# Squares for the norm behind an output projection, taken between its last weight units, and two gain vectors computed earlier

### What does this kernel compute?

```python
    mix = jnp.concatenate([attn, ssm], axis=-1) @ w_out[l]
    x = x + gate_m * mix
    h = rms_norm(x, norm_ffn_g[l]) * (1.0 + scale_f) + shift_f
    x = x + gate_f * conv_ffn(h, w_up[l], conv_ffn_w[l], conv_ffn_b[l], w_down[l])
```

### What was edited?

The 16 squares behind the first output projection are split by chunk. ScalarE squares the four tiles of chunk 0 after the cast of the projection's last unit, those of chunk 1 after the cast of the up projection's first unit, those of chunk 2 after the cast of its second unit, and those of chunk 3 when VectorE has added that chunk. TensorE sums four tiles after each of the four units of the last chunk, into bank 0, which that chunk does not use; before the first four it waits until chunk 2 has left its banks. The sums and their order are the same. Besides, in both blocks VectorE computes the norm's scale vector (`gains_of`: a bias add and a multiply on small tiles) ahead of the variance instead of after the reciprocal.

```diff
-            def chunk(u0, e0, n0, kind, n_all=UNITS, i0=0):
+            def chunk(u0, e0, n0, kind, n_all=UNITS, i0=0, after=None):
                 def body(c, par_):
...
                         last.then_inc(units_used, 1)
+                        if after is not None:
+                            after(i)
                 return body
...
             stat(3)
-            chunk_runs(pe, 0, 4, OUT1, chunk(U_OUT1, OUT1, N_ATT, "cols", N_F1))
-            stat(4)
+            chunk_runs(pe, 0, 3, OUT1, chunk(U_OUT1, OUT1, N_ATT, "cols", N_F1))
+
+            def sums_between(i):
+                if i == 0:
+                    pe.wait_ge(act_evac, OUT1 + 5)
+                    pe.wait_ge(dve_evac, OUT1 + 5)
+                stat(4, range(4 * i, 4 * i + 4))
+            chunk(U_OUT1, OUT1, N_ATT, "cols", N_F1, after=sums_between)(3, (OUT1 + 3) % 2)
             chunk_runs(pe, 0, FFN_A, UP1A, chunk(U_UP1A, UP1A, N_F1, "cols"))
...
-            def skip_evac(u0):
-                def f(c, par_):
-                    act.nop().then_inc(act_evac, 1)
-                return (f, none, none)
-
...
-            stream(U_OUT1, OUT1, 0, 4, skip_evac(U_OUT1), U_UP1A)
-            act.wait_ge(dve_evac, UP1A + 2)
-            stat(4, xs, N_F1)
+            def mix_squares(c):
+
+                act.wait_ge(n_lo, N_F1)
+                act.wait_ge(dve_evac, OUT1 + 3 + c)
+                for k in range(4 * c, 4 * c + 4):
+                    q = sq_base[4] + k
+                    act.wait_ge(sq_used, q - 3)
+                    A(tmp[:, q % 4], xs[k], ACT.Square).then_inc(sq_ready, 1)
+
+            hi(0, 2, U_OUT1)
+            hi(0, 3, U_OUT1)
+            for c in range(1, 4):
+                hi(c, 0, U_OUT1)
+                hi(c, 1, U_OUT1)
+                chunk_done(c - 1, U_OUT1)
+                act.nop().then_inc(act_evac, 1)
+                hi(c, 2, U_OUT1)
+                hi(c, 3, U_OUT1)
+            mix_squares(0)
+            hi(0, 0, U_UP1A)
+            mix_squares(1)
+            hi(0, 1, U_UP1A)
+            mix_squares(2)
+            chunk_done(3, U_OUT1)
+            act.nop().then_inc(act_evac, 1)
+            mix_squares(3)
             root(4)
...
             dve.wait_ge(dve_evac, UP1A + 2)
+            gains = gains_of(SCALE_F, "ffn_g")
             var(4, D)
             inverse(4)
-            norm(N_F1, 4, xs, gains_of(SCALE_F, "ffn_g"), [mod[:, SHIFT_F + k:SHIFT_F + k + 1] for k in range(KT)], 0)
+            norm(N_F1, 4, xs, gains, [mod[:, SHIFT_F + k:SHIFT_F + k + 1] for k in range(KT)], 0)
...
+            gains = gains_of(MODS + SCALE_F, "ffn_g2")
             var(7, D, 7)
             inverse(7)
-            norm(N_F2, 7, xs, gains_of(MODS + SCALE_F, "ffn_g2"),
+            norm(N_F2, 7, xs, gains,
                  [mod[:, MODS + SHIFT_F + k:MODS + SHIFT_F + k + 1] for k in range(KT)], 0)
```

### What does the profiler show before the change?

One profiled execution on the slowest core, in us unless ns is written; L12 is line 12 of the kernel. 1 busy time (PEld: TensorE's weight loads), 2 busy tenths in 40 slices (PEclk: granted clock), 3 DMA queues, 4 the chain that ended last, 5 costly groups with the idle time before them and its releaser, 6 DMA issues.

```text
span 2678.8 us, 51419 instructions
## 1 busy us (share of the span) xinstructions
PE 2479.5 (93%) x21636; PEld 2402.8 (90%) x21636; DVE 1873.9 (70%) x2215; ACT 1114.1 (42%) x1179; POOL 96.7 (4%) x184
## 2 busy tenths in 40 slices
PE   4899977999999999999979998999999999999997
PEld 4899747989999999999879887888999999999997
DVE  6988878777777767777668666667877544555544
ACT  3344323355543334443343345433554533344432
POOL 0020000000000000000000000000000000000000
PEclk8999968999999999999989999989999999999999
DMA  8988825957776877777748322216576445455442
GB/s 363 421 313 333 310 79 208 357 189 282 269 295 260 340 265 281 278 272 294 270 180 327 116 102 94 92 65 252 215 272 250 179 167 188 173 178 183 173 174 109
DMA packets 87914, 613.56 MB, mean 229 GB/s; under 512 B 9576, under 2 KB 13168, under 8 KB 14320
## 3 DMA queue, kind: packets, MB, share of 16 engines
q1 hardware_dynamic: 64608, 442.95, 44.2%
q0 software_dynamic: 23184, 168.83, 16.7%
HBM read 607.54 MB, written 4.21 MB: 228 GB/s over the span
## 4 chain that ended last, share of the span: by engine, by line
PE 82%; DVE 12%; ACT 3%; issue 2%; DMA 1%; SPq 0%; DVEq 0%; ACTq 0%
PE ps L693 24%; PE ps L694 24%; PE ps L695 24%; DVE first_raw L1493 2%; PE ps L690 2%; DVE w_lo L1481 2%; DMA first_raw<-in_ada_stream 1%; PE ps L579 1%; PE ps L826 1%; ACT w_hi L1020 1%; DVE rstd L1512 1%; PE ps L473 1%; DVE tmp L1520 1%; DVE xbc L1625 1%; PE ps L723 1%
## 5 line engine op out<-in xcount | busy, mean ns | idle before, releaser
L693 PE MATMUL ps<-h_hi,w_hi 128*128 128x256 f32 x4480 | 1287.0, 287 | 78.3 <-DVE h_lo L1606 33.7
L694 PE MATMUL ps<-h_lo,w_hi 128*128 128x256 f32 x4480 | 1278.1, 285 | 0.0
L695 PE MATMUL ps<-h_hi,w_lo 128*128 128x256 f32 x4480 | 1277.3, 285 | 0.0
L693 PEld LDWEIGHTS ps<-h_hi,w_hi 128*128 128x128 f32 x4480 | 870.4, 194 | 87.5 <-DVE h_lo L1606 35.8
L1477 DVE TENSOR_TENSOR w_lo<-w_raw,w_hi 128x2048 fp32r<-128x2048 f32 x307 | 701.6, 2288 | 337.5 <-ACT w_hi L1014 337.4
L1014 ACT CAST w_hi<-w_raw 128x2048 fp32r<-128x2048 f32 x306 | 582.4, 1908 | 726.7 <-DMA w_raw<-in_w_stream 718.9
L694 PEld LDWEIGHTS ps<-h_lo,w_hi 128*128 128x128 f32 x4480 | 871.0, 194 | 0.4
L695 PEld LDWEIGHTS ps<-h_hi,w_lo 128*128 128x128 f32 x4480 | 870.6, 194 | 0.0
L693 PE MATMUL ps<-hid_hi,w_hi 128*128 (+1 forms) x1408 | 397.4, 282 | 21.8 <-issue 21.8
L694 PE MATMUL ps<-hid_lo,w_hi 128*128 (+1 forms) x1408 | 397.5, 282 | 0.0
L695 PE MATMUL ps<-hid_hi,w_lo 128*128 (+1 forms) x1408 | 397.0, 282 | 0.0
(11 more groups left out here) (333 smaller groups left out, 1521.7 us busy)
## 6 DMA issues: line engine op xcount, KB each, us to landing
w_raw<-in_w_stream SPq DMA_DIRECT2D x376, 1024.0 KB, 4.9
ada_raw<-in_ada_stream POOLq DMA_DIRECT2D x160, 1024.0 KB, 7.1
first_raw<-in_ada_stream SPq DMA_DIRECT2D x32, 1024.0 KB, 10.1
x<-in_x_t SPq DMA_DIRECT2D x1, 2048.0 KB, 10.1
x_kept<-x SPq DMA_DIRECT2D x1, 2048.0 KB, 7.3
out_t<-x SPq DMA_DIRECT2D x4, 512.0 KB, 2.7
ada_c<-in_c SPq DMA_DIRECT2D x1, 1024.0 KB, 4.8
ada_c<-in_c POOLq DMA_DIRECT2D x1, 1024.0 KB, 5.0
```

Source lines behind the costliest of these rows:

```text
L693: mm(o, hi, r_hi, start=first, stop=False, **kw)
L694: mm(o, hi, r_lo, start=False, stop=False, **kw)
L695: return mm(o, lo, r_hi, start=False, stop=last, **kw)
```

### How fast was the old version?

| | before |
|---|---|
| median of 3 runs | 2680.48 us (2678.86 to 2681.39) |
| the profiled execution's own time | 2680.76 us |
| span in its profile | 2678.8 us |
| TensorE (PE) busy | 2479.5 us, 93% |
| VectorE (DVE) busy | 1873.9 us, 70% |
| ScalarE (ACT) busy | 1114.1 us, 42% |
| chain that ended last | PE 82%, DVE 12%, ACT 3%, issue 2%, DMA 1% |

### What was expected?

TensorE was taken to set the pace in the output projection's last chunk, busy 22.78 of 23 us. 11.4 us added less 6.2 saved, about 5.2 slower plus a little for the third group, gave 2686.0 us, range 2682.0 to 2690.0.

### What happened to the run time?

Run time stayed within half a per cent, up by 0.24%.

| | before | after |
|---|---|---|
| median | 2679.21 us (2675.46 to 2684.88, 15 runs) | 2687.13 us (2681.66 to 2690.0, 15 runs) |
| ratio, 95% interval | | 1.0024 [1.0017, 1.0032] |
| span of the profiled execution | 2678.8 us | 2686.6 us |
| TensorE busy | 2479.5 us, 93% | 2481.7 us, 92% |

The account below looks back on a forecast made before the run.

Parts of the forecast that it names:

- 11.4 us added to the output projection: Output projection's last chunk: twelve sums moved into TensorE's gapless stream, with a 4.2 us wait and lost clock, add 11.4 us.
- 6.2 us saved behind it: Tail and norms: four sums instead of 16 save 5.4 us, two VectorE steps moved from each norm save 0.4 + 0.4.
- the first wait: Before the first four moved sums: TensorE stands 4.2 us, as chunk 0's squares follow a late cast ending at 516.12.
- the cold matmuls behind it: After the 4.2 us stand TensorE sums at 3.4 us for four tiles, with 0.3 us more on the next unit.
- The price of a sum in the stream: Last chunk of the projection: a tile's sum costs 0.43 us at full clock, a group of four 1.7 us.
- The clock: TensorE falls to its lower clock after the 4.2 us stand, as in the old tail after 2.3 us idle.
- the way that the forecast saw to end not slower: Clock survives the 4.2 us wait: about 2 us less, 2683.5 us; chance of ending within 0.2% given as 0.43.
- The second and the third group: Later moved sums: second finds squares ready; third is close, its cast's load requested 8 us later, adding 0 to 4 us.

### Why was the prediction right?

The forecast was 2686 us, a little over 0.2% slower, from 11.4 us added to the output projection (its terms as printed add to 11.3) and 6.2 us saved behind it and at the second block's norm. The kernel took 2687.13 us, 1.0024 [1.0017, 1.0032] of the time before, so that the loss is clear, but not that it is over 0.2%. The mechanism was the one forecast. That the sum came so near is in part luck: the first wait was 0.7 us shorter than reckoned, and the cold matmuls behind it 0.8 us dearer.

**The main cause.** The moved squares stand in ScalarE's program behind casts of weight units, and each cast waits for a load: the cast ahead of the first group waited 2.34 us for its weights, ran from 514.82 us on, and the squares began where it ended, at 516.62. TensorE had no gap in this stretch (busy for 22.78 of 23 us before the change), so a late square stops it, and a stop of 3.4 us also cost it its clock. With each group of squares put ahead of the cast that it stood behind, and everything else left alone, the stretch from the start of the output projection to the start of the up projection took 110.7 us instead of 119.2, and the kernel 2678.4 us, a ratio of 0.9994 [0.9982, 1.0005] to the kernel before: within that interval, the whole slowdown was in the order on ScalarE.

**Saved behind the projection.** Predicted were 5.4 us for four sums instead of 16, and 0.4 us for each of two scale vectors. The tail, from the projection's end to the first matmul of the up projection, shrank from 17.7 to 11.8 us, by 5.9 us, and with nothing but the vectors computed earlier the step from reciprocal to first scaled tile is 0.44 us shorter at either place. With the squares and sums of the first three chunks left out the kernel took 2670.4 us, 0.9971 [0.9961, 0.9981] of before: the saving is real, and by the interval 5.1 us or more reach the end of the kernel.

**The price of a sum in the stream.** Twelve sums were reckoned at 0.43 us each at the upper level of the clock; without waits they lengthened the projection by 5.0 us, 0.42 us each. Leaving the old tail they saved 5.5 us, the 5.9 less the vector's 0.4. So moving them is nearly a trade of equals even at best. What there is to gain comes from the old tail's part at the lower clock: granted were 0.57 in the first 3.9 us of its sums and 1.00 behind, and the 16 sums took 8.85 us, 0.55 us each.

**The first wait.** The step was that TensorE stands for 4.2 us, because the cast of the projection's last unit ended at 516.1 us in the trace before, 3.7 us after TensorE would ask. By the idle time of the profile it stood for 3.4 us (3.5 us from the unit's end to the first sum): counted from the start of the projection, that cast began at 78.0 us instead of the 79.0 of the trace that was read, since its weights landed sooner. In the run with matmuls of no use put into the wait, the sums started 4.2 us after the unit, so both lengths occur.

**The clock.** The forecast read it off the old tail, where TensorE had idled for 2.3 us and the squares then came 0.85 us apart. The granted clock after the new wait was 0.50, 1.2 GHz, and the four sums took 3.2 us against 3.4 predicted. Its after-effect on the next unit was sized too small: 1.3 us instead of 0.3, for which the forecast named no row. With the wait filled by 30 matmuls of no use the clock stayed at 1.00, and the time from the first group of sums to the second fell by 2.75 us. So the way that the forecast saw to end not slower, a clock that survives the wait, priced at 2 us, did not occur, and would have been worth 2.75 us. The Trainium skill, TensorE: Matmul & The Clock Gate, section "HAM oscillation — how this bites in real kernels", describes a matmul kernel in which long waits for a DMA between bursts of matmuls drop the engine to its lower clock, so that the next burst starts cold. This trace agrees, with 0.50 granted behind the wait of 3.4 us. The wait of 1.28 us before the third group cost no clock, and in the old tail 2.29 us already did.

**The second and the third group.** The second was expected to find its squares ready, and did: they began at 522.82 us, and TensorE took them up at 527.48 without a wait. The third was left at 0 to 4 us, because its cast waits for a load that is requested only once the delayed TensorE has finished a unit. It waited 1.3 us in the profiled run and not at all in the run with the filled wait. The clock stayed at 1.00 there. That term, and the unit behind the first wait less what the first wait was shorter, are why the projection grew by 12.8 us and not by 11.4.

**The sum.** 12.8 us added and 5.9 us saved make 6.9 us in the profiled stretch; with 0.4 us saved at the second block's norm that is 6.5 us, and the means of the times say 6.4 us. So close an agreement is luck, with executions that spread over 8 us and a third wait that came in one run and not in another.

### What carries over to other kernels?

Before work is moved into a busy stretch, look at which instruction it will stand behind on the engine that prepares it: an engine with idle time is still late if its program is parked on a wait for something else, so put the ready work ahead of that wait. Work that leaves a tail is not free where it lands: here a sum cost 0.42 us in the full stream, and with the order on ScalarE put right the tail was 6.6 us shorter, the projection 5.0 us longer, and 1.6 us were left in this stretch, the scale vector's 0.4 us among them. The time of the whole kernel does not tell them from nothing. A wait on TensorE is priced with the cold matmuls behind it: here 3.4 us of wait cost about 2.75 us more, as filling the wait showed.

### What did the runs show of the hardware beyond what was expected?

Short idle times differ in what they do to TensorE's clock. Its stretches of sums, first in the kernel before (the old tail, in two parts), then in the changed kernel (third group, and the tail), then with the squares put ahead of the casts (the tail); PEclk is the granted clock, 1.00 for 2.4 GHz:

```profile
core 0: us, PE busy (x) PEld busy (x) DVE busy (x) ACT busy (x) POOL busy (x), PEclk, DMA share, GB/s
532.07:536.00 3.93, 3.93 (x11) 3.16 (x12) 1.60 (x1) 2.39 (x7) 0.00 (x0) 0.57 0.48 200
536.00:541.00 5.00, 4.90 (x23) 3.98 (x21) 0.00 (x0) 3.39 (x9) 0.00 (x0) 1.00 0.00 0
...
536.40:538.00 1.60, 1.60 (x8) 1.42 (x9) 0.00 (x0) 0.77 (x3) 0.00 (x0) 1.00 0.65 230
546.40:549.70 3.30, 3.25 (x8) 2.17 (x8) 1.87 (x3) 0.82 (x3) 0.00 (x0) 0.58 0.60 253
...
534.60:537.30 2.70, 2.64 (x8) 1.73 (x8) 1.85 (x3) 0.81 (x3) 0.00 (x0) 0.72 0.76 319
```

After the wait of 1.28 us four sums took 1.97 us with 1.00 granted. After 2.34 to 2.35 us in the tail, four sums took 3.32 us in the changed kernel, 3.37 us with the wait filled and 3.59 us with the other sums left out, but 2.64 us with the squares put first: for the same idle time a larger part of them ran at the upper level (granted clock 0.72 against 0.58). After 3.38 us they took 3.75 us, all at 0.50. A price for a wait of some 2 us therefore needs a range of about 1 us even in the same place.
